# Moving the sample tile's mixer from the end of a decoder layer into its first phase

### Which function is being tuned?

```python
x <- LN1(alpha*x + 0.5*SwiGLU_1(x))
x <- LN2(alpha*x + W_out[ attention | HGRN2 ](x))     # the token mixer
x <- LN3(alpha*x + 0.5*SwiGLU_2(x))
# HGRN2, per sequence, head and chunk, from the state S (128 x 128):
o = (q*exp(b)) @ S + tril((q*exp(b)) @ (k*exp(-b)).T) @ v
S = exp(b_last) * (S + (k*exp(-b)).T @ v)             # b: running sum of log f
```

### Which lines change?

The sample's mixer is taken out of the tail and done in the first phase.

- Its input projection (`sample_in`) goes between the rows of the second product of group (4, 5); its pieces follow that group's in the ring. `sample_log`, `sample_scan`, `sample_exp`, `sample_mult` follow the last two rows.
- Its attention and recurrence (`sample_step(u)`) go behind the 22 w13 units of tile 6, on all engines. The recurrence takes 16 steps of four sequences: one state tile is 128 x 512 f32 (256 KB), in seven buffers (`NS0`); a step has one masked-value product on DVE, one matmul of 512 columns for the state (four of 8 columns for the output), and an add and a multiply on DVE. Attention takes all 16 sequences at a time. The gate of tile 6 becomes tanh with `gated_hidden`, and its layer norms' square roots move to POOL.
- Its output projection follows row 1 of tile 6's second product, its layer norm the rows and `mixer(0)`, its x2 is transposed in `project(0)` and stored.
- Its last feed-forward forms a group (sample, 7), `TAIL`, with one pass over the pieces. The group begins with six sample units; the x2 transposes of tile 7 follow them.
- Working space for this comes from the attention masks' part of the constants (`damp`), which is left out of the first load and loaded in two halves of 512 KB before `mixer(0)` needs it, and from free parts of the arena and xTb.
- All 23 conversions are issued before tile 7's raw x and the caches (`load_cache`, on POOL's queue) are asked for; before, five stood behind. The layer norm parameters are loaded once more in each of tile 6 and mixer 0. The copies of the old caches (DRAM to DRAM) go to mixer 2, the new rows of the caches to mixer 0.

The diff, cut to its core (the first `sample_step` is PE's, the second DVE's):

```diff
+TAIL = (SAMPLE, 7)
+NSTEP = 16
+NS0 = 7
...
 def units(g):
+    if g == TAIL:
+        first = [(SAMPLE, j) for j in range(6)] + [(7, j) for j in range(6)]
+        return first + [(ti, 2 * p + c) for p in range(3, NPIECE_FF) for ti in g for c in range(2)]
     return [(ti, 2 * p + c) for p in range(NPIECE_FF) for ti in g for c in range(2)]
...
 def ring_order():
-    out = [("A", g[0], p) for g in GROUPS for p in range(NPIECE_FF)]
+    out = []
+    for i, g in enumerate(GROUPS):
+        out += [("A", g[0], p) for p in range(NPIECE_FF)]
+        if i == 2:
+            out += [("I", SAMPLE, p) for p in IN]
+        if i == 3:
+            out += [("O", SAMPLE, p) for p in range(2)]
...
-    out += [("I", SAMPLE, p) for p in IN] + [("C", 7, p) for p in range(NPIECE_FF)]
-    out += [("O", SAMPLE, p) for p in range(2)] + [("C", SAMPLE, p) for p in range(NPIECE_FF)]
-    return out
+    return out + [("C", TAIL[0], p) for p in range(NPIECE_FF)]
...
+            return PAIRS[1 + r % 2][h] if stg == "A" and ti in (4, 5, 6) else PAIRS[r % 3][h]
...
+        def sample_state(k):
+            h, q = divmod(k, 4)
...
+            e.wait_ge(s0b_ok.sem, s0b_ok.at(k))
+            for i in range(4):
+                b = 4 * q + i
+                ins = e.matmul(ps[7][:, h * 128 + b * 8:h * 128 + (b + 1) * 8], lhsT=S0b[k % 2][:, blk(i)], rhs=qhs[:, h, b * 8:(b + 1) * 8],
+                               start=False, stop=(b == 15))
...
+            claim(5)
+            e.wait_ge(vm_ok.sem, vm_ok.at(k))
+            e.matmul(ps[5][:], lhsT=Ktoks[:, blk(h)], rhs=Vm[k % 2], start=True, stop=True).then_inc(full[5].sem, full[5].up("su", k))
...
+        def sample_step(u):
+            if u == 1:
+                sample_ready()
+                sample_decay()
+            if u in (4, 5):
+                sample_keys(u - 4)
+            if u in (7, 8):
+                sample_scores(u - 7)
+            if u in (9, 10):
+                sample_new_scores(u - 9)
+            if u in (12, 14):
+                sample_pv((u - 12) // 2)
+            if u == 16:
+                sample_back(0)
+                sample_back(1)
+            if 4 <= u < 4 + NSTEP:
+                sample_state(u - 4)
+            if u == 21:
+                sample_sums()
...
-        def mixer_sample():
...
+        e.wait_ge(x1T_in.sem, x1T_in.at(SAMPLE))
+        for u, (ti, j) in enumerate(units(TAIL)):
+            if u == 6:
+                for m in range(4):
+                    x_transpose("x2", 7, m)
+                wait_xTa("x2", 7)
+            w13_unit("C", ti, j)
+        for ti, m in rows(TAIL):
             for h in range(2):
-                w2_unit("C", 7, m, h)
-        mixer_sample()
...
+        def sample_step(u):
...
+            if 5 <= u < 5 + NSTEP:
+                k = u - 5
+                S_ = S0f[k % NS0].rearrange("p (b v) -> p b v", b=4)
+                h, q = divmod(k, 4)
+                e.wait_ge(full[5].sem, full[5].at("su", k))
...
+                e.tensor_tensor(out=S_, in0=ps[5][:].rearrange("p (b v) -> p b v", b=4), in1=S_, op=ALU.add).then_inc(
+                    evac[5].sem, evac[5].up("su", k))
...
+                e.tensor_tensor(out=S_, in0=S_, in1=EBL[:, h, 4 * q:4 * q + 4].unsqueeze(2).to_broadcast([128, 4, 128]), op=ALU.mult).then_inc(
+                    upd_ok.sem, upd_ok.up(k))
+            if 3 <= u < 3 + NSTEP:
...
+                e.tensor_tensor(out=Vm[k % 2].rearrange("p (b v) -> p b v", b=4), in0=his[:, None, blk(h)].to_broadcast([128, 4, 128]),
+                                in1=seqm[:, 4 * q:4 * q + 4].unsqueeze(2).to_broadcast([128, 4, 128]), op=ALU.mult).then_inc(
+                    vm_ok.sem, vm_ok.up(k))
...
             if t == 0:
                 for step in range(2):
                     late_rows(len(GROUPS) - 1, step)
...
             for c in range(4):
                 in_query(t, c)
+            if t == 0:
+                ln_apply("B", SAMPLE, 0)
             for c in range(4):
                 in_gate(t, c)
...
-        for ti, n in ((3, 1), (4, 2), (5, 8), (6, 1), (7, 6)):
+        for ti, n in ((3, 1), (4, 2), (5, 10), (6, 1), (7, 9)):
             for k in range(cvt.n // 16, cvt.n // 16 + n):
                 convert(k)
+            if ti == 7:
+                load_cache()
             load_xstage(ti, ti - 1)
-        for k in range(cvt.n // 16, len(CONV)):
-            convert(k)
...
+        def load_s0(k):
+            h, q = divmod(k, 4)
+            if k >= NS0:
+                e.wait_ge(sn_out[k % NS0].sem, sn_out[k % NS0].at(k - NS0))
...
+        def states(k0, n):
+            for k in range(k0, min(k0 + n, NSTEP)):
+                store_s(k)
+                if 0 < k and k + NS0 - 1 < NSTEP:
+                    load_s0(k + NS0 - 1)
...
             nxt = ("A", GROUPS[i + 1][0]) if i + 1 < len(GROUPS) else ("I", 0)
             pieces = range(NPIECE_FF) if nxt[0] == "A" else IN
+            if i == 2:
+                b = w2_bank("A", 5, 3, 1)
+                e.wait_ge(full[b].sem, full[b].at("w2", "A", 5, 3, 1))
+                for k in range(2, NS0):
+                    load_s0(k)
             ring(*nxt, pieces[3])
             load_next(*rw[-2])
+            if i == 3:
+                load_ln(1)
             load_next(*rw[-1])
...
                 for p in range(5, NPIECE_FF):
                     ring(*nxt, p)
+                    if i == 2:
+                        states(*((0, 1) if p == 5 else (2 * p - 11, 2)))
...
-        e.dma_start(out=cst[:, 128:NCST], in_=cst_d[:, 128:NCST]).then_inc(consts.sem, consts.dma())
+        e.dma_start(out=cst[:, C_SCAN:NCST], in_=cst_d[:, C_SCAN:NCST]).then_inc(consts.sem, consts.dma())
```

More of the change, by code:

```diff
@@ L129 @@
 NCHUNK = 22
-KC_BANK = 1
+NSTEP = 16
+NS0 = 7
 PITCH = 8
@@ L153, in group_of @@
 def group_of(stg, ti):
-    for g in GROUPS:
-        if stg == "A" and ti in g:
+    for g in GROUPS if stg == "A" else (TAIL,):
+        if ti in g:
             return g
@@ L378, in emit @@
     UNIT = {("A", ti, j): u for g in GROUPS for u, (ti, j) in enumerate(units(g))}
+    UNIT.update({("C", ti, j): u for u, (ti, j) in enumerate(units(TAIL))})
     ROW = {("A", ti, m): r for g in GROUPS for r, (ti, m) in enumerate(rows(g))}
+    ROW.update({("C", ti, m): r for r, (ti, m) in enumerate(rows(TAIL))})
     def gate_bank(stg, ti, j):
@@ new lines, in sample_ready, with sample_decay @@
+        def sample_ready():
+            for p, c in in_chunks(SAMPLE):
+                b = IN_BANK[SAMPLE, p, c]
+                e.wait_ge(evac[b].sem, evac[b].at("in", SAMPLE, p, c))
+            e.wait_ge(qm_ok.sem, qm_ok.at(SAMPLE))
+            e.wait_ge(km_ok.sem, km_ok.at(SAMPLE))
+        def sample_decay():
+            claim(6)
+            for h in range(4):
+                ins = e.transpose(psT6[:, blk(h)], khs_s[:, h, :], identb[:])
+            ins.then_inc(full[6].sem, full[6].up("ktok"))
+            claim(4)
+            for h in range(4):
+                ins = e.matmul(ps[4][:, blk(h)], lhsT=khs_s[:, h, :], rhs=qhs[:, h, :], start=True, stop=True)
+            ins.then_inc(full[4].sem, full[4].up("sa"))
@@ new lines, in sample_keys, with sample_scores @@
+        def sample_keys(hf):
+            claim(6)
+            e.wait_ge(ck_ld.sem, 16)
+            for b in range(8):
+                ins = e.transpose(psT6[:, blk(b)], cks[:, blk(8 * hf + b)], identb[:])
+            ins.then_inc(full[6].sem, full[6].up("kts", hf))
+        def sample_scores(g):
+            bk = 4 + 2 * g
+            claim(bk)
+            for hf in range(2):
+                e.wait_ge(evac[6].sem, evac[6].at("kts", hf))
+            for b in range(16):
+                ins = e.matmul(ps[bk][:, b * 32:(b + 1) * 32], lhsT=KTs[64 * g:64 * g + 64, blk(b)],
+                               rhs=qTs[64 * g:64 * g + 64, 0:4, b * 8:(b + 1) * 8], start=True, stop=True)
+            ins.then_inc(full[bk].sem, full[bk].up("sc", g))
@@ new lines, in sample_back, with sample_sums @@
+        def sample_back(g):
+            bk = 4 + 2 * g
+            claim(bk)
+            for j in range(4):
+                ins = e.transpose(ps[bk][:, j * 65:(j + 1) * 65], oTs[g][0:65, blk(j)], cst[0:65, C_ID:C_ID + 65])
+            ins.then_inc(full[bk].sem, full[bk].up("pv", SAMPLE, 0, g))
+        def sample_sums():
+            claim(5)
+            e.wait_ge(osq_ok.sem, osq_ok.at(SAMPLE))
+            e.matmul(ps[5][:], lhsT=onesf, rhs=osq, start=True, stop=True).then_inc(full[5].sem, full[5].up("sss"))
+            claim(4)
+            e.wait_ge(oan_ok.sem, oan_ok.at(SAMPLE, 0))
+            for c in range(4):
+                ins = e.transpose(psT4[:, blk(c)], mixs[:, blk(c)], identb[:])
+            ins.then_inc(full[4].sem, full[4].up("mixs"))
@@ L991, in phase1 @@
             for r, (ti, m) in enumerate(rw):
+                if i == 2 and r < 6:
+                    for p, c in SCHUNK[r]:
+                        in_evac(SAMPLE, p, c)
+                        if (p, c) == (P_KV, 0):
```

(19 more changed lines are left out.)

855 lines of the change are left out of this document (453 added, 402 removed).

### What did one profiled run look like?

One profiled execution on the slowest core, in us unless ns is written; L12 is line 12 of the kernel. 1 busy time (PEld: TensorE's weight loads), 2 busy tenths in 40 slices (PEclk: granted clock), 3 DMA queues, 4 the chain that ended last, 5 costly groups with the idle time before them and its releaser, 6 DMA issues.

```text
span 2810.2 us, 44974 instructions; the slowest of 8 cores (2795.4 to 2810.2 us)
## 1 busy us (share of the span) xinstructions
PE 2584.6 (92%) x14472; PEld 1250.0 (44%) x14472; DVE 1433.7 (51%) x2444; ACT 817.5 (29%) x1692; POOL 188.4 (7%) x334
## 2 busy tenths in 40 slices
PE   4999999999989999999999999999999999988236
PEld 2555444544434444444444444444444444443124
DVE  1335412511523557558567676585675665714442
ACT  2111211211111433433424315324343253211221
POOL 0000000000000001001010010010010100100000
PEclk9999999999999999999999999999999999999557
DMA  8996893792683533724425335334254253352424
GB/s 232 245 223 151 181 184 92 169 182 81 128 210 128 177 131 129 254 106 165 165 92 197 136 112 192 121 141 167 98 181 150 97 194 136 111 204 95 137 66 173
DMA packets 93502, 430.68 MB, mean 153 GB/s; under 512 B 12832, under 2 KB 31136, under 8 KB 58400
## 3 DMA queue, kind: packets, MB, share of 16 engines
q1 hardware_dynamic: 86272, 387.70, 40.6%
q0 software_dynamic: 7008, 40.11, 10.5%
HBM read 407.98 MB, written 87.56 MB: 176 GB/s over the span
## 4 chain that ended last, share of the span: by engine, by line
PE 82%; DMA 6%; issue 4%; DVE 4%; SPq 2%; ACT 1%; POOL 1%; DVEq 0%; POOLq 0%; ACTq 0%
PE ps L484 44%; PE ps L498 22%; PE ps L519 4%; DMA wst<-scr_win 3%; PE ps L511 3%; PE ps L605 1%; PE ps L536 1%; DVE xres L1187 1%; DMA mixT<-xin 1%; DVE st L1177 1%; DMA wst<-scr_w13a 1%; DMA wst<-scr_w13b 1%; PE ps L582 1%; PE ps L569 1%; PE ps L559 1%
## 5 line engine op out<-in xcount | busy, mean ns | idle before, releaser
L484 PE MATMUL ps<-xTa,wst 128*128 128x512 bf16 (+1 forms) x4928 | 1042.2, 370 | 34.8 <-DMA wst<-scr_w13a 12.7
L484 PEld LDWEIGHTS ps<-xTa,wst 128*128 128x128 bf16 x4928 | 464.0, 99 | 571.7 <-issue 65.6
L498 PE MATMUL ps<-Wbig,hT 128*128 128x512 bf16 x2332 | 517.2, 379 | 0.0
L498 PEld LDWEIGHTS ps<-Wbig,hT 128*128 128x128 bf16 x2332 | 222.9, 98 | 263.7 <-issue 6.8
L1240 DVE TENSOR_TENSOR hT<-sil,ps 128x512 bf16<-128x512 f32 (+1 forms) x132 | 81.9, 620 | 387.6 <-PE ps L484 374.9
L871 ACT ACTIVATE sil<-ps 128x512 f32<-128x512 f32 (+1 forms) x220 | 117.4, 533 | 537.4 <-PE ps L484 537.4
L1169 DVE SCALAR_TENSOR_TENSOR xres<-ps,xres 128x512 f32<-128x512 f32 x198 | 133.3, 687 | 224.0 <-PE ps L498 216.2
L484 PE MATMUL ps<-xTb,wst 128*128 128x512 bf16 x1056 | 235.0, 381 | 0.0
L1208 DVE SCALAR_TENSOR_TENSOR sil<-sil,ps 128x512 f32<-128x512 f32 x176 | 120.8, 686 | 221.3 <-ACT sil L848 220.0
L519 PE MATMUL ps<-xTb,wst 128*128 128x512 bf16 (+1 forms) x968 | 198.7, 363 | 8.7 <-DMA wst<-scr_win 5.4
L848 ACT ACTIVATE sil<-ps 128x512 f32<-128x512 f32 x176 | 105.1, 597 | 308.3 <-PE ps L484 308.2
(11 more groups left out here) (179 smaller groups left out, 2305.2 us busy)
## 6 DMA issues: line engine op xcount, KB each, us to landing
wst<-scr_w13b SPq DMA_DIRECT2D x99, 1024.0 KB, 5.2
wst<-scr_win SPq DMA_DIRECT2D x54, 1024.0 KB, 7.0
wst<-scr_w13a SPq DMA_DIRECT2D x44, 1024.0 KB, 5.5
lnbuf<-lnp SPq DMA_DIRECT2D x38, 512.0 KB, 6.0
wst<-scr_wout SPq DMA_DIRECT2D x18, 1024.0 KB, 4.9
xres<-xin SPq DMA_DIRECT2D x33, 512.0 KB, 10.7
x1d<-xres SPq DMA_DIRECT2D x33, 512.0 KB, 6.0
xres<-x1d SPq DMA_DIRECT2D x33, 512.0 KB, 3.6
```

The lines of the kernel that those rows point to most:

```text
L484: ins = e.matmul(ps[b][:, 0:N], lhsT=W[:, kc * 512 + u * 256 + c * 128:kc * 512 + u * 256 + (c + 1) * 128], rhs=x_[:, kc, 0:N], start=(kc ...
L498: ins = e.matmul(ps[b][:], lhsT=hT_of(stg, ti)[:, j, blk(m)], rhs=Wbig[:, j * 1024 + h * 512:j * 1024 + (h + 1) * 512], start=(j == 0), st ...
```

### How fast was the old version?

| | us |
|---|---|
| runs before: median (3 runs) | 2842.03 (2841.75 to 3053.63) |
| the profiled execution, own time | 2811.74 |
| its span on the slowest core (core 7) | 2810.2 |
| spans of the eight cores | 2795.4 to 2810.2 |
| PE busy in the span | 2584.6 (92%) |
| DVE busy | 1433.7 (51%) |
| ACT busy | 817.5 (29%) |

### What was expected?

TensorE was taken to bound the kernel, with a serial chain as its bad tail. The tail's -184.5, added work and smaller savings sum to -161.7 us: span 2648.5, median 2680.3 us, range 2642 to 2722.

### What happened to the run time?

| | before | after |
|---|---|---|
| time, median (all runs) | 2841.9 us (2811.8 to 3053.6, 4) | 2677.5 us (2648.8 to 2679.1, 4) |
| span of core 7 | 2810.2 us | 2638.9 us |

The account below looks back on a forecast made before the run.

Parts of the forecast that it names:

- tail from the mixers' end: After the last mixer: 367.1 us removed, one group of sample and tile 7 in its place, giving back 184.5 us.
- steps on TensorE: Beside tile 6: the sample mixer's transposes, scores, values and state matmuls cost TensorE 16.1 us, ends 12.5 and 23.
- waits beside tile 6: Tile 6's units: late VectorE at the stage's start 3 us, mask units 1; 4 us taken, ends 0 and 25.
- conversions' stall gone: Tile 6's first pieces: a 12.7 us TensorE stall and 1.7 us of half clock go, 14.4 us back.
- first projection: First mixer: sample's layer norm on VectorE 2.6 us, parameters' reload about 2 more; 5 us taken, ends 2 and 9.
- start: First load burst: 1 MB of mask constants leaves it, saving 2 us, ends 0 and 4.
- the sum of 149.7: Tail from tile 7's first unit: its units, 16 sample units, second-product rows, half clock, last norm and store, 149.7 us.
- C: Rival, engine handovers: VectorE leaves TensorE 1.5 us short per unit, first mixer at its upper end; 2710 us, chance 0.13.
- B: Rival, late weight pieces beside tile 6: eight could stall 10 us each, 2760 us, half of them 2720; chance 0.13.
- D: Rival, SP in lockstep beside tile 6: 11 serial landings of 25.6 us, 2870 us, slower than before; chance 0.01.
- E: Rival, no effect: a bank or buffer leaves the sample's chain standing alone beside tile 6; 2814 us, chance 0.03.
- The 30.3 us carried over to the median: Whole kernel: before's median lay 30.3 us above its profiled execution; the same difference was added to the forecast time.

Follow-up runs that it names:

- footing: The kernel after, unchanged, run once more on the chip of the runs beside it: ratio to before 0.937, median 2652.8 us.
- the order experiment: Kernel after with tile 7's four x2 transposes behind the tail's second sample unit, not the sixth: ratio to before 0.937, mean span 2627.7 us.
- both orders: Kernel after with tile 7's x2 transposes behind the second sample unit and tile 6's transposed-tile store earlier in SP's queue: ratio to before 0.9345.

### Why the prediction held, and where its steps did not

The span of core 7 was forecast as 2648.5 and is 2638.9. The difference of 9.6 is a sum of misses of both signs. In us, forecast and measured; the last column has the mean of the eight cores, footing against the profile of before:

| term | forecast | core 7 | mean of cores |
|---|---|---|---|
| tail from the mixers' end | -184.5 | -184.5 | -178.9 |
| sample's projection | +10.2 | +10.6 | +10.6 |
| steps on TensorE | +16.1 | +13.0 | the three together |
| waits beside tile 6 | +4 | +1.6 | +1.8 |
| conversions' stall gone | -14.4 | -14.4 (on the kernel before) | |
| output projection | +3.9 | +3.5 | +3.4 |
| first projection | +5 | +8.3 | +7.4 |
| start | -2 | -3.4 | -0.5 |
| mixers | 0 | -6.0 | -3.3 |
| sum | -161.7 | -171.3 | -159.5 |

By the mean of the cores the forecast is thus 2.2 us off, and there too misses cancel. The start differs by some 10 us among the cores of one run, so no run shows its term.

*The tail.* The total is exact on core 7, and partly by luck: before the change the cores' tails were 360 to 369 us and core 7's, from which the forecast was made, is 3 above their mean. The structure is right: the order experiment shows that the transposes behind the six units are a serial piece. But VectorE's layer norms ended 17.0 us after the last output projection, not 13.5, because row 2's x1 landed late, a wait that the kernel before did not have there:

```profile
2456.78 1.29 DVE L1295 SCALAR_TENSOR_TENSOR xres<-ps,xres 128x512 f32<-128x512 f32 x2 [3.60 <-DMA xres<-x1d]
```

while the units left behind the norms took 4.5 us and not 7.5. Why that row is late (SP has the sample's two loads ahead of it now) was not tried. After the start, nothing in the sum of 149.7 moved: 149.5.

*The steps.* Mis-sized: the narrow matmuls were priced at the 0.056 us of 128 columns. At the full clock 8 columns take 0.026, 32 columns 0.031 in the scores and 0.038 in the value products, and the f32 transposes 0.061 in place of the 0.19 taken. With 512-column matmuls this sums to 12.7; 13.0 is 91.5 less 76.9 and the waits. By the Trainium skill (TensorE: Matmul & The Clock Gate, "Wait — 56ns, not 53.3ns?") small matmuls start no closer than some 25 ns; the trace agrees, at 26 for 8 columns and above it for 32, and the forecast's estimate with that figure, 12.1, was nearer to 13.0.

*Beside tile 6.* VectorE 81% (forecast 75 to 85), DMA 84% (forecast near 75): 77 us of all engines, 8 more than summed. With an extra product VectorE was 89% busy, and that cost 2.6 to 3.2 us, so C's 88% would have been a few us, not 25. The estimate from the Trainium skill (DMA: Bandwidth & Descriptors, "Measured"), one transfer after another, was 128 us; the stage took 91.5 with all of them, so here small transfers overlap.

*The stall.* Right to a tenth on core 7 in the kernel before (12.8 over the cores), and worth more in the kernel after.

*The first projection.* The wrong step. It summed VectorE's layer norm (2.6) and the reload (2). In the kernel after, no wait of TensorE's is put down to that norm; what holds it is the store of the transposed tile: it was asked for 16.5 us into the stage instead of 15.4 and took 12.1 us instead of 8.5, and asked for earlier it gives all but 0.8 us back. That the reload of 1 MB, asked for just ahead of it, made its landing longer is likely and not shown, as the early store went ahead of a row and a piece too. The norm's cost comes to light only once the store is early (2.3 us and the half clock behind it). The 8.3 us are 3.6 more in the wait for the queries (8.3 for 4.75), 0.9 for a piece, 2.3 more for ScalarE's last casts, some 1.0 more of half clock behind the longer wait, and 0.4 for the sample's own x2 transpose.

*The mixers'* -6.0 can't be called a gain of the change. They take 1478 to 1485 us over the cores before (mean 1481.3) and 1471 to 1485 after (means 1479.7 and 1477.9 in the two profiles), but 1483.5 with both orders. Part of core 7's difference is TensorE's waits for pieces of scr_win, 13.6 us before, 9.0 after, 11.8 in the footing.

*Rivals.* B did not happen, and happens when the conversions stay (three late pieces, +21 us there). D's mechanism is there, at a median of 8 us a store and not 25.6. Its reckoning missed in form: the stage does not wait until serial landings fill it; each round of two units holds one, so it starts to lengthen once a landing passes some 8 us and the buffers in hand are used up, far below the 23 us of the forecast. Only one of two loads stands so, some five in all, so by this count a landing would have to be longer than 23 for a kernel slower than before; no run tried that. The reason given for its low chance (the store was issued a unit earlier) is wrong for every second state; short landings are what kept it away. With three and four buffers it cost 101 and 55 us of the stage and was still under the 162 that the rest gains. E did not happen.

*The footing.* The 30.3 us carried over to the median matched, but by luck: in the profile of after they are two cores at a clock of 0.81 in the first group, which the forecast did not know. The repeated run had none of it and a median of 2652.8. No profile shows what made before's median longer; the run of before of 2848.4 us, beside the footing, has just cores 0 and 1 long (2846.8 and 2837.8, at 0.95).

### What carries over to other kernels?

A serial chain at the end of a program is worth nearly its whole length once it fits into the gaps of a stage with other work: here the tail gave back 184.5 us, and TensorE paid 27 for the same work elsewhere. What to check is that stage's DMA, since queued transfers (here the conversions) turn into late weights. Price a lockstep by following the queue instruction by instruction, with what stands ahead of each wait: buffers that look generous (four) were a landing short. And when a stage stalls on a store or load, look first at where in the queue it is asked for.

### What did the runs show of the hardware?

- In the profile of after, cores 0 and 1 had a granted clock of 0.81 for 150 us of full work, with the other six at 1.00: 31 matmuls of 512 columns took 8.58 us, where 32 took 7.07 on core 7 (28 us in all).
- At the full clock matmuls of 8 columns start 0.026 us apart, of 32 columns 0.031 to 0.038, f32 transposes of 65 rows 0.061.
- A VectorE product of 512 columns with all operands bf16 took 0.42 us and added 0.28 of busy time; with one f32 operand 0.68 and 0.52.
